# Two trunk layers on one core: products with few columns in 64-column strips, w_ada sums between the last dense unit's products

### What does this kernel compute?

```python
for l in range(2):
    mod = silu(c) @ w_ada[l] + b_ada[l]                 # six vectors of 1024 for each group
    sh1, sc1, g1, sh2, sc2, g2 = split(mod, 6)
    mix = token_mixer(x * (1 + sc1) + sh1)              # attention, RWKV-7 (two directions), GLA (two directions)
    x = layer_norm(alpha * x + g1 * mix)
    h = x * (1 + sc2) + sh2
    f = dense_ffn(h) if l == 0 else moe_ffn(h)
    x = layer_norm(alpha * x + g2 * f)
# GLA: 4 heads, key 32, value 64
att = einsum('bnthk,bnshk,bntshk->bnhts', q, k, dec); o = einsum('bnhts,bnshv->bnthv', att, v)
# RWKV low rank: a = sigmoid(a0 + (h @ a_a) @ a_b), rank 64 in each direction
# moe_ffn: logits = h @ router (8 columns); top 2; softmax of the two; weighted sum of two experts
```

### What was edited?

It does the following:

- Products with few columns of output (`late_rows`, the turns of w_ada, router logits, routing slots, `cen`, the RWKV x product, the final RWKV state) are issued as two products with 64 weight columns each, which write the two halves of the partitions.
- The router goes by chunks of hT, both streams at each chunk.
- The dense loop's last turn is written out; `late_rows` of tiles 0 to 15 are issued one at a time between products of the last two units. Tiles 16 to 23 come within and behind the layer norm.
- VectorE multiplies three w_ada tiles beside each dense unit rather than two, until all are done; their loads are ordered to match.
- GLA scores are one product for each head over its 32 rows of keys, without the copies of the queries masked by head (the mask moves to the start state); A's low rank uses the 64 rows of its direction.

```diff
-LATE_OF_UNIT = [[2 * u + 2, 2 * u + 3] for u in range(DENSE_UNITS - 3)] + [[18, 19, 20], [21, 22, 23], []]
-LATE_FIRST, LATE_MID = 8, 19
+LATE_OF_UNIT = [[t for t in range(3 * u + 2, 3 * u + 5) if t < ADA_TILES] for u in range(DENSE_UNITS)]
+LATE_FIRST, LATE_MID = 8, 16
...
-                    for c in range(2):
-                        mm(bk(4 + d, 2, TOK)[:, c, :], abB[:, 256 * d + P * c:256 * d + P * c + P], aaT,
+                for c in range(2):
+                    for d, x in enumerate(HALVES):
+                        mm(bk(4 + d, 2, TOK)[:, c, :], abB[x, 256 * d + P * c:256 * d + P * c + P], aaT[x],
                            start=True, stop=True)
...
-                            last = mm(bank[2 + d][:, 64 * h:64 * h + 64], AKQ[d][:, c, 0, i, :],
-                                      Vn[:, st, 64 * h:64 * h + 64], start=(st == 0), stop=True, skip_group_check=True)
+                            for x in HALVES:
+                                last = mm(bank[2 + d][x, 64 * h:64 * h + 64], AKQ[d][:, c, 0, i, x],
+                                          Vn[:, st, 64 * h:64 * h + 64], start=(st == 0), stop=True,
+                                          skip_group_check=True)
...
                 for x in range(4):
-                    last = mm(bank[4 + x][:, :], KcG[:, x, :], Qx[:, x, :, :], start=True, stop=True)
+                    for h in range(4):
+                        rows = slice(32 * h, 32 * h + 32)
+                        last = mm(bk(4 + h, 4, P)[:, x, :], KcG[rows, x, :], Qx[rows, x, :],
+                                  start=True, stop=True)
...
                         for h in range(2):
-                            last = mm(cols[:, h, st:st + 1], late_sum[t][:, 256 * st + P * h:256 * st + P * h + P],
-                                      C("ones")[:, 0:1], start=True, stop=True)
+                            for x in range(2):
+                                a = 256 * st + P * h + H * x
+                                last = mm(cols[HALVES[x], h, st:st + 1], late_sum[t][:, a:a + H], C("ones")[:, 0:1],
+                                          start=True, stop=True)
...
+            def gate_up(par, k, h_from=None, between=None):
...
+                    if between:
+                        between()
...
+                        if between and m % 3 == 2:
+                            between()
...
+                def next_late():
+
+                    if done[0] == 0:
+                        pe.wait_ge(sem("dense_hid"), DENSE_UNITS - 1)
+                    late_rows(done[0], done[0] + 1)
+                    done[0] += 1
+
                 turn(0)
-                with pe.Fori(1, DENSE_UNITS // 2) as i:
+                with pe.Fori(1, DENSE_UNITS // 2 - 1) as i:
                     turn(i)
-                pe.wait_ge(sem("dense_hid"), DENSE_UNITS - 1)
-                late_rows(0, LATE_MID)
-                down(0, (DENSE_UNITS + 1) // 2, DENSE_UNITS, final=True)
+                k = DENSE_UNITS // 2
+                gate_up(1, k)
+                down(0, k, DENSE_UNITS - 2)
+                pe.wait_ge(sem("dense_hid"), DENSE_UNITS - 2)
+                gate_up(0, k + 1, between=next_late)
+                next_late()
+                down(1, k, DENSE_UNITS - 1, between=next_late)
+                assert done[0] == LATE_FIRST
+                down(0, k + 1, DENSE_UNITS, final=True, between=next_late)
+                assert done[0] == LATE_MID
...
-                for st in range(2):
-                    last = acc(bank[st][:, 0:NE], [(hT[:, c, P * st:P * st + P], router[:, c, :]) for c in range(KC)],
-                               h_from=12 if st == 0 else None)
+                for c in range(KC):
+                    pe.wait_ge(sem("h_ready" if c % 2 == 0 else "h_act"), (12 if c % 2 == 0 else 8) + c // 2 + 1)
+                    for st in range(2):
+                        for x in range(2):
+                            a = P * st + H * x
+                            last = mm(bank[st][HALVES[x], 0:NE], hT[:, c, a:a + H], router[:, c, :],
+                                      start=(c == 0), stop=(c == KC - 1))
...
-                        for h in range(4):
-                            last = scaled(Qx[:, x, h, :], Qh, C("hm32")[:, h:h + 1])
-                        chained(last)
+                        last = mul(KcG[:, x, :], ckT[:, cols], EGn[:, x, :])
+                        v.scalar_tensor_tensor(Qx[:, x, :], cqT[:, cols], 32.0 ** -0.5, EG[:, x, :], ALU.mult, ALU.mult)
```

More of the change, by code:

```diff
@@ L190, in shaped @@
         def shaped(v, shape):
-            names = "abcd"[:len(shape)]
+            names = "abcdef"[:len(shape)]
             if len(shape) < 2:
@@ L254, in build_program @@
         glog, gtm, ecg = cut(512), cut(512), cut(2)
-        EG, EGn, Qh = cut(4, P), cut(4, P), cut(P)
-        Qx, KcG, attT = cut(4, 4, P), cut(4, P), cut(4, 4, P)
-        K2g, K2gn, s0gc = cut(2, P), cut(2, P), cut(2, 64)
+        EG, EGn = cut(4, P), cut(4, P)
+        Qx, KcG, attT = cut(4, P), cut(4, P), cut(4, 2, 2, P)
+        K2g, K2gn, s0gc = cut(2, P), cut(2, P), cut(2, 4, 64)
         oc, gsq = cut(512), cut(512)
@@ L528, in _ @@
             for u in range(DENSE_UNITS):
[L529 to L532, removed]
+                unit_loads("dense", None if u < 2 else u, u % 2, dense[:, :, u], LATE_OF_UNIT[u - 1] if u >= 2 else [])
+                if u == 1:
+                    for t in LATE_OF_UNIT[0][1:]:
+                        late_load(t)
             layer_params(1)
@@ L650, in ada_turn @@
                 for h in range(2):
-                    last = mm(cols[:, h], rowbuf[:, g % 2, P * h:P * h + P], C("rows8"), start=True, stop=True)
+                    for x in range(2):
+                        a = P * h + H * x
+                        last = mm(cols[HALVES[x], h], rowbuf[:, g % 2, a:a + H], C("rows8"), start=True, stop=True)
                 last.then_inc(sem("ada_turned"), 1)
@@ L754, in attention_and_inputs @@
                 evacuated(pe, l, "gate_gla")
-                for d in range(2):
-                    for c in range(2):
-                        mm(bk(4 + d, 2, TOK)[:, c, :], abB[:, 256 * d + P * c:256 * d + P * c + P], aaT,
+                for c in range(2):
+                    for d, x in enumerate(HALVES):
+                        mm(bk(4 + d, 2, TOK)[:, c, :], abB[x, 256 * d + P * c:256 * d + P * c + P], aaT[x],
                            start=True, stop=True)
@@ L787, in rwkv_stream @@
                         for c in range(2):
-                            last = mm(bank[4][:, 2 * d + c:2 * d + c + 1],
-                                      sigz[:, st, 256 * d + P * c:256 * d + P * c + P], C(f"cen{d}"),
-                                      start=True, stop=True)
+                            for x in range(2):
+                                a = 256 * d + P * c + H * x
+                                last = mm(bank[4][HALVES[x], 2 * d + c:2 * d + c + 1], sigz[:, st, a:a + H],
+                                          C(f"cen{d}"), start=True, stop=True)
                 last.then_inc(sem("cum_done"), 1)
@@ L910, in rwkv_stream @@
                         for c in range(2):
-                            last = acc(bk(7, 4, P)[:, 2 * d + c, :],
-                                       [(Vn[:, 0, P * c:P * c + P], K2n[0][:, 2 * d + c, :]),
-                                        (nU[d][:, P * c:P * c + P], K2n[1][:, 2 * d + c, :])])
+                            for n, source in enumerate((Vn[:, 0, :], nU[d])):
+                                for i, x in enumerate(HALVES):
+                                    a = P * c + H * i
+                                    last = mm(bk(7, 4, P)[x, 2 * d + c, x], source[:, a:a + H],
+                                              K2n[n][:, 2 * d + c, x], start=(n == 0), stop=(n == 1))
                     last.then_inc(sem("fs_done"), 1)
@@ L956, in norm_and_gla @@
                         for d in range(2):
-                            pairs.append((cv[:, st, 64 * h:64 * h + 64], attT[:, 2 * st + d, h, :]))
+                            pairs.append((cv[:, st, 64 * h:64 * h + 64], attT[:, h, st, d, :]))
                             if st == 1:
-                                pairs.append((s0gc[:, d, :], Qx[:, 2 * st + d, h, :]))
+                                pairs.append((s0gc[:, d, h, :], Qx[:, 2 * st + d, :]))
                         last = acc(bk(2, 2, TOK)[64 * i:64 * i + 64, c, P * st:P * st + P], pairs)
@@ L972, in norm_and_gla, with last_rows @@
                 next_gates(6 if l == 0 else 1)
-            def last_rows(out, weights, x):
+            def last_rows(out, weights, x, between=None):
                 for m in range(KC):
+                    if between:
+                        between()
                     for c in range(2):
@@ L1038, in layer_norm @@
                     late_rows(LATE_MID + 1, ADA_TILES)
-            def gate_up(par, k, h_from=None):
```

(62 more changed lines are left out.)

### Where does the old version spend its time?

One profiled execution on the slowest core, in us unless ns is written; L12 is line 12 of the kernel. 1 busy time (PEld: TensorE's weight loads), 2 busy tenths in 40 slices (PEclk: granted clock), 3 DMA queues, 4 the chain that ended last, 5 costly groups with the idle time before them and its releaser, 6 DMA issues.

```text
span 1953.9 us, 30002 instructions
## 1 busy us (share of the span) xinstructions
PE 1867.4 (96%) x13132; PEld 1450.7 (74%) x13132; DVE 565.9 (29%) x1344; ACT 233.8 (12%) x495; POOL 11.6 (1%) x24
## 2 busy tenths in 40 slices
PE   6998999999999999989989999999999999999996
PEld 4877788878888987878877666676666676688753
DVE  1344431286578324454332000001110000200103
ACT  0121121020000132213112000000000000000001
POOL 0000000000000000000000000000000000000000
PEclk9999999999999699999998999999999999999999
DMA  9433434256656233112307999999999999988794
GB/s 389 157 129 139 169 108 152 108 215 244 279 229 257 87 132 109 66 47 87 109 1 303 421 421 420 420 421 421 421 420 421 421 420 421 414 325 301 275 421 165
DMA packets 73729, 511.32 MB, mean 262 GB/s; under 512 B 9346, under 2 KB 10818, under 8 KB 12036
## 3 DMA queue, kind: packets, MB, share of 16 engines
q1 hardware_dynamic: 72964, 508.82, 65.0%
q0 software_dynamic: 640, 0.66, 0.1%
HBM read 507.74 MB, written 1.70 MB: 261 GB/s over the span
## 4 chain that ended last, share of the span: by engine, by line
PE 55%; DMA 7%; DVE 2%; ACT 0%; issue 0%; SPq 0%; ACTq 0%; DVEq 0%
PE bank L626 23%; PE bank L1155 10%; PE bank L1169 7%; DMA area<-in_moe 7%; PE bank L1179 5%; PE bank L998 3%; PE bank L1190 1%; PE bank L1035 1%; PE bank L847 1%; PE bank L831 0%; PE bank L807 0%; PE bank L837 0%; PE bank L978 0%; PE bank L1162 0%; DVE area L1593 0%
## 5 line engine op out<-in xcount | busy, mean ns | idle before, releaser
L626 PE MATMUL bank<-hT,area 128*128 128x256 f32 (+1 forms) x2080 | 459.8, 381 | 2.7 <-DVE hT L1598 2.5
L626 PEld LDWEIGHTS bank<-hT,area 128*128 128x128 f32 (+1 forms) x2080 | 391.2, 189 | 65.9 <-issue 8.4
L626 PEld LDWEIGHTS bank<-mixer,area 128*128 128x128 f32 x2720 | 312.3, 192 | 21.5 <-issue 19.9
L626 PE MATMUL bank<-mixer,area 128*128 128x128 f32 x2720 | 315.3, 275 | 2.4 <-DVE mixer L1819 1.4
L1593 DVE TENSOR_TENSOR hT<-hT,bank 128x256 f32<-128x256 f32 x154 | 64.9, 421 | 715.4 <-ACT hT L1526 577.0
L1155 PE MATMUL bank<-area,mixer 128*64 128x256 f32 x2240 | 252.7, 380 | 6.9 <-DMA area<-in_moe 6.9
L1155 PEld LDWEIGHTS bank<-area,mixer 128*64 128x64 f32 x2240 | 163.2, 137 | 100.7 <-issue 32.0
L1169 PE MATMUL bank<-area,hT 128*128 128x512 f32 x336 | 153.8, 601 | 0.0
L1179 PE MATMUL bank<-area,hT 128*64 128x512 f32 x560 | 127.6, 597 | 2.7 <-DMA area<-in_moe 2.3
L1169 PEld LDWEIGHTS bank<-area,hT 128*128 128x128 f32 x336 | 60.5, 190 | 71.5 <-issue 71.5
L1179 PEld LDWEIGHTS bank<-area,hT 128*64 128x64 f32 x560 | 37.9, 136 | 67.2 <-issue 61.3
(11 more groups left out here) (310 smaller groups left out, 1385.8 us busy)
## 6 DMA issues: line engine op xcount, KB each, us to landing
area<-in_moe SPq DMA_DIRECT2D x336, 1024.0 KB, 25.9
area<-in_mix SPq DMA_DIRECT2D x62, 1024.0 KB, 4.8
area<-in_ada SPq DMA_DIRECT2D x48, 1024.0 KB, 9.2
area<-in_dense SPq DMA_DIRECT2D x33, 1024.0 KB, 6.9
cst<-in_cst SPq DMA_DIRECT2D x1, 2185.5 KB, 19.1
xT<-in_xT SPq DMA_DIRECT2D x1, 1024.0 KB, 16.1
out_yT<-xT SPq DMA_DIRECT2D x4, 256.0 KB, 2.5
mixer<-in_wbB SPq DMA_DIRECT2D x2, 256.0 KB
```

The source lines that it names most:

```text
L626: last = mm(out, a, b, start=(n == 0), stop=(n == len(pairs) - 1), **kw)
```

### What were the times without the change?

| What | Value |
|---|---|
| time, median of 3 runs | 1959.67 us (1959.0 to 1966.57) |
| profiled execution | 1955.74 us, span 1953.9 us |
| TensorE busy, weight loads busy | 1867.4 us (96%), 1450.7 us (74%) |
| VectorE busy, ScalarE busy | 565.9 us (29%), 233.8 us (12%) |
| granted TensorE clock over the span | 0.982 |
| granted clock, 620 to 640, 640 to 660, 660 to 680 us | 0.81, 0.50, 0.92 |
| granted clock, 1020 to 1040 us | 0.62 |
| DMA, 640 to 660 us and 1040 to 1060 us | 0 GB/s, 422 GB/s |

### Did it help?

Run time went down by 1.2%.

The changed kernel takes 1936.46 us (median of 4 runs, 1934.94 to 1938.63) against 1959.34 us: a ratio of 0.988, 95% interval 0.9866 to 0.9894, or 22.9 us.

A forecast was written before the change was run, and what follows sets the result against it. TensorE was taken to set the pace in all three places changed, the expert stage moving with the end of routing. Terms 18.9 - 1.5 + 3.7 + 6 = 27 us off 1959.34 us gave 1932 us, range 1920 to 1946.

The forecast's parts named there:

- the mixers' 7.2 us less a quarter: Mixers: savings on GLA scores, low rank and smaller strips, about a quarter lost to waits on VectorE; entered as 6 us.
- The sums, forecast 17.4 us net: End of dense stage: w_ada sums in strips among full products save 18.9 us, less 1.5 us given back behind the variance.
- the seven tiles behind the variance: Layer norm: seven tiles instead of four behind the norm's variance, 5.6 us where 3.63 us stood, about 1.5 us given back.
- That spreading the sums keeps the clock up: End of dense stage: 16 tiles spread among full products keep the clock up; 128 pairs at 100 ns, 18.9 us saved.
- The router, forecast 3.7 us: Router: four strip pairs remain after the last hT chunk instead of 20 records; routing and expert loads come 3.7 us earlier.
- The mixers, forecast 6 us: Both layers' mixers: GLA scores, low rank and smaller strips save 6 us after waits on VectorE.
- The GLA part: Mixers: GLA scores by 32-row groups fall from 7.2 us over both layers to an estimated 3 us.
- the 3 us for the low rank and the strips of RWKV: Mixers: the low rank and the smaller strips give some 3 us more, before waits on VectorE.
- The way to the other side: Sums: a strip costs a full record's 113 ns, 256 take 29 us, seven tiles 12.7 us; near 1965 us; slower 0.02.

### Why was the prediction right, and where its terms were not?

The forecast was 1932 us, in a range of 1920 to 1946 us; the kernel takes 1936.46 us, 22.9 us less than before where 27 us were forecast. The main cause is the one it named: before, TensorE added 19 tiles of w_ada's row sums in one piece of one-column products, 28.7 us during which the granted clock fell to 0.50 (1.2 of 2.4 GHz), and the 32 products behind ran slow too (10.05 instead of 7.07 us). From the start of the dense stage to layer 1's first product the kernel before takes 277.3 us, the changed one 257.8 us. With full products put back in one piece and everything else changed, that stage took 277.2 us and the kernel 1952.44 us. That the total came out near is in part luck: the sums won some 2 us more than forecast, the router and the mixers some 4 to 6 us less, and the expert stage, which the forecast took as unchanged, gave some back. Two terms were also rounded in its favour: seven tiles at 5.6 us in place of 3.63 us give back 2.0 us, where 1.5 us stood, and the mixers' 7.2 us less a quarter are 5.4 us, where 6 us stood. By its own figures the sum is 26 us.

**The sums, forecast 17.4 us net, measured 19.5 us.** The forecast put a strip pair among the large products at 100 ns, and the sums with the slow products behind them at 31.7 us before and 12.8 us after. That was right: 95 ns a pair, and 12.2 us after. The term that was off is the seven tiles behind the variance, which were to give back 1.5 us. They gave back nothing: they took 3.89 us, where four full tiles took 3.63 us before, and from the layer norm's first product to layer 1's first it is 12.6 us in both kernels (667.14 to 679.73 before, 645.66 to 658.25 after):

```profile
667.14 3.62 PE L1035 MATMUL bank<-area,cst 128*128 128x256 f32 x16
...
679.73 19.19 PE L626 MATMUL bank<-hT,area 128*128 128x256 f32 x80 [0.34 <-DVE hT L1598]
```

**That spreading the sums keeps the clock up, and so makes the gain.** True as a mechanism, but not needed for it. Four kernels separate the two parts:

| | in one piece | between products |
|---|---|---|
| full products | 1952.44 us, stage 277.2 us (27.5 and 16.7) | 1940.16 us, stage 264.5 us (14.3 and 17.2) |
| two strips | 1937.05 us, stage 259.7 us (14.1 and 12.6) | 1936.46 us, stage 257.8 us (12.2 and 12.6) |

In brackets stand what the sums cost ahead of the layer norm, with the products that they slow down, and the stretch of the layer norm with its seven tiles. The rest of the stage is 233.0 us in each, the dense products at full clock: 226.1 us up to the sums in the kernel before (402.4 to 628.52) and 6.9 us for the last 32 records (1001.37 to 1008.28, in the second layer). The kernel before has 31.7 and 12.6 us.

Placing full products between others won 12.3 us of the time, strips in one piece 15.4 us, and both together no more than strips alone can be shown to have won. Ahead of the layer norm the two parts overlap, because each removes time at half clock: either takes some 13 us off the 27.5 us, both together 15.3 us. Within the layer norm, where the seven tiles stand in one piece in all four kernels, only strips help, by 4 to 5 us. In one piece ahead of it the strips still let the clock fall (0.71 over 620 to 640 us, 9.75 us for the 32 records behind), but the piece is only 11.3 us long. Between products the clock stayed at 1.00 until the seven tiles and then fell into the start of layer 1 (0.90 over 660 to 680 us), so that most of the 1.9 us that strips between products won over strips in one piece went again in layer 1's mixers (265.0 against 263.6 us).

The Trainium skill, "TensorE: Matmul & The Clock Gate", section "LDWEIGHTS (loading the stationary operand)", gives the time of a weight load in ns as its columns divided by 1.2. By that, as an estimate, a full load takes 107 ns and two of 64 columns, one after the other, as long, so strips would win nothing. For full products the trace is near it, with 113 ns a record in a row at full clock (32 records in 3.63 us). For strips it disagrees: in the kernel with strips in one piece, seven tiles of 56 pairs took 3.43 us at a granted clock of 1.00, 61 ns a pair. The same page, section "Measured speedup vs the span model", gives 3.07 times for four tiles of 32 rows at 512 moving columns. The GLA scores, now four products of 32 rows and 128 moving columns in place of one of 128 rows and 512, are near that with 3.1 times: from their first record to the next product 3.44 us before (271.57 to 275.01) and 1.10 us after (271.86 to 272.96).

**The router, forecast 3.7 us, measured 2.0 us.** The step that failed was that an earlier end of the logits, the products with the router's weights, brings the expert loads forward by as much. The products after the last hT chunk did shrink from 4.44 to 1.03 us (eight strip pairs are left, where the forecast counted four), but VectorE then waited 2.58 us for ScalarE's exponential, which stands behind 4.05 us of work on xT and a table load of 1.28 us; before, VectorE did not wait there. Counted from the start of those products, the exponential starts after 5.49 us in both kernels (1024.49 to 1029.98, 1004.84 to 1010.33). The 2 us that are left are work now done before it, the routing slots' product among it, for which VectorE waited 1.38 us in the kernel before. With the old router put back, the way to the first expert load was 95.0 us, against 93.1 us.

**The mixers, forecast 6 us, measured 1.5 to 3.6 us in the traces and nothing in the time.** From the rotation product, with which the heads' work begins, to the norm product of the GLA output, both layers together took 473.8 and 475.5 us in the two profiles of the kernel before, 475.9 us with the mixers' part undone and 472.3 us in the changed kernel. The GLA part was right: from the norm product of the RWKV output to that of the GLA output each layer took 54.7 us before (238.7 to 293.4, 888.2 to 942.9) and 52.6 or 52.5 us after (238.9 to 291.5, 870.7 to 923.2). The step that failed is the 3 us for the low rank and the strips of RWKV: they gave nothing that is left. From the rotation product to the norm product of the RWKV output, layer 0 took 180.1 us before and 180.0 us after, and layer 1 became longer, 187.2 us (683.5 to 870.7) after 184.3 us (703.9 to 888.2). There the granted clock falls more often. Windows of the kernel before, and then of the changed one over the same work:

```profile
740.00:760.00 20.00, 20.00 (x133) 16.67 (x132) 7.62 (x8) 5.37 (x7) 0.00 (x0) 1.00 0.31 107
820.00:840.00 20.00, 14.79 (x198) 13.31 (x193) 7.95 (x26) 6.76 (x15) 2.42 (x4) 1.00 0.04 8
840.00:860.00 20.00, 18.80 (x122) 15.80 (x123) 12.04 (x33) 1.16 (x2) 0.00 (x0) 0.91 0.15 54
860.00:880.00 20.00, 19.19 (x486) 17.77 (x487) 8.46 (x20) 4.16 (x11) 0.00 (x0) 1.00 0.15 56
```

```profile
738.50:758.50 20.00, 20.00 (x77) 14.87 (x76) 10.17 (x17) 4.16 (x10) 0.00 (x0) 0.91 0.15 54
818.50:838.50 20.00, 17.48 (x115) 14.47 (x116) 12.46 (x37) 2.48 (x4) 0.00 (x0) 0.91 0.16 54
838.50:858.50 20.00, 18.82 (x474) 17.07 (x473) 9.36 (x23) 3.68 (x9) 0.00 (x0) 1.00 0.17 56
858.50:878.50 20.00, 19.04 (x169) 15.31 (x170) 4.21 (x7) 7.11 (x12) 0.00 (x0) 0.91 0.00 1
```

A window of 20 us at 0.91 lacks 9% of its cycles, some 1.8 us; after the change there are three where there was one. Over the eight traces this stretch of layer 1 goes roughly with the clock: 184.3 us at a mean of 0.99 (the kernel before), 185.2 and 185.5 us at 0.98 (the mixers' part undone, and the second profile of the kernel before), 185.3 to 187.2 us at 0.96 or 0.97 (the five others). In layer 0, too, the three kernels with the old mixers ran at 1.00 (179.6 to 180.5 us) and the five with the new ones at 0.98 or 0.99 (179.4 to 181.5 us), so that the clock may hide a gain of 1 to 2 us there. No run varied the clock here, so that it took back the gain is argued and not shown. In the time the mixers' part is worth nothing that can be measured: without it the kernel took 1936.79 us.

**Left out of the forecast: short falls of the clock in the expert stage.** The profiled spans differ by 17.1 us: 21.7 us up to the first expert load, less 4.6 us given back behind it, at the same 421 GB/s. Two windows of the kernel before, and then of the changed one, each 640 to 660 us behind the first expert load and 25 to 5 us before the end:

```profile
1678.00:1698.00 20.00, 16.65 (x109) 14.19 (x110) 7.55 (x12) 1.36 (x3) 0.00 (x0) 1.00 1.01 421
1928.90:1948.90 20.00, 11.58 (x48) 8.47 (x48) 13.77 (x29) 6.34 (x11) 0.00 (x0) 0.94 0.00 0
```

```profile
1656.30:1676.30 20.00, 16.64 (x92) 13.38 (x89) 7.55 (x12) 1.37 (x3) 0.00 (x0) 0.91 1.02 422
1911.80:1931.80 20.00, 11.58 (x44) 8.91 (x42) 13.68 (x29) 6.35 (x11) 0.00 (x0) 0.88 0.00 0
```

VectorE and ScalarE do the same work in both, the clock differs. (The 0.94 of the kernel before is a fall at its very end, which every trace has.) Over all eight traces the length of the stage goes with these two falls: 915.9 and 916.1 us with neither (the kernel before, twice), 917.8 to 918.4 us with one of them (four kernels), 919.5 and 920.5 us with both (the one with strips in one piece and the changed kernel). So each goes with about 2 us. Why one execution has them and another not wasn't tried. Open too is why the kernel with full sums in one piece was 8.2 us faster than before (interval 5.9 to 12.5 us) when its profile shows 2 us for the router and little else; its profiled run, 1957.36 us, was its slowest.

**The way to the other side**, each strip at the full products' 113 ns and so about 1965 us, did not come: a pair of them costs 95 ns between large products and 61 ns in a row.

### What carries over to other kernels?

In a run of one-column products TensorE's weight loads were busy nearly all the time (19.10 of 20.00 us), and the clock fell while the profile showed TensorE busy throughout: read the granted clock by windows, and count the slow products behind the run with it. Issuing such products in 64-column strips, or a tile at a time between large ones, cured most of it here, and the second cure added little to the first. Price a small product between large ones by what the large ones lose as well: by its own start and the next it took 0.56 us a tile, in truth 0.76 us. Before crediting a shorter product, follow the next engine of the chain: here ScalarE's queue took back 1.4 of the 3.4 us that the router's products won.

### What did the runs show of the hardware that was not expected?

- The clock fell to 0.50 while TensorE was busy for 20.00 of 20.00 us (640 to 660 us, with full one-column products in one piece), and in strips too (0.71 over 620 to 640 us); the same products between large ones ran at 1.00.
- In a row at full clock a full one-column record took 113 ns (32 in 3.63 us) and a pair of 64-column strips 61 ns (56 in 3.43 us). Between large products, with what those lose, a tile of eight full records cost 0.90 us and a tile of eight strip pairs 0.76 us, where in a row it took 0.91 us and 0.49 us. So going from 128-column products to strips and back cost some 0.27 us each time, more than half of the 0.42 us that strips save in a row; why was not tried.
- Products of 32 rows on 128 columns of weights overlapped: 32 records of 128 moving columns in 1.10 us, 34 ns each, where 8 records of 512 moving columns over 128 rows took 3.44 us, 430 ns each or 107 ns for 128 columns.
